# Moving small steps, loads and waits in the feed-forward part of a hybrid encoder layer, with the scan's narrow steps left on VectorE

### Which function is being tuned?

```python
def _trunk(x, ...):
        h = _rms_norm(x, norm_mix[i])
        q, k, v, g, u = jnp.split(h @ w_in[i], [...], axis=-1)
        ret = _retention(q, k, v, g, ret_gn_gain[i])      # 4 heads, both directions
        ssm = _s5(u, ...)                                 # complex diagonal scan, both directions, GLU
        x = x + jnp.concatenate([ret, ssm], axis=-1) @ w_out[i]
        h = _rms_norm(x, norm_ffn[i])
        x = x + _conv_ffn(h, w_up[i], conv_w[i], conv_b[i], w_down[i])
    return _rms_norm(x, norm_final)

def _conv_ffn(h, w_up, conv_w, conv_b, w_down):
    z = h @ w_up                                          # 1024 -> 2 x 2816
    zp = jnp.pad(z, ((0, 0), (1, 1), (0, 0)))
    z = zp[:, :-2] * conv_w[0] + zp[:, 1:-1] * conv_w[1] + zp[:, 2:] * conv_w[2] + conv_b
    val, gate = jnp.split(z, 2, axis=-1)
    return (jax.nn.gelu(gate) * val) @ w_down
```

### What was edited?

Seven edits. (1) The border column of the convolution goes to ScalarE: in the first half one more one-element activation per value or gate (last column times the first tap plus bias, into `zcarry`), in the second one 128x2 copy per unit and one more one-element activation each; the main activation writes one column less. VectorE loses L1416, L1421, L1427 and their waits, TensorE the waits on L1427. (2) The scan is dealt out by kind: two wide "in" instructions in a unit, then six narrow ones, 24 or 30 narrow ones behind the adds of the first two down tiles of a pass, the "carry" instructions behind those of tiles 3 to 6 and 9 to 12, all ahead of the final norm. (3) `U` is loaded into `ctab` (`Ubh`, the same 16 KB as the scanned state) once the last copy to `Fs` is done, ahead of the y stores of tiles 14 and 15; the reload of the tables into `ctab` in sequence 1 waits for the products that read `U`. (4) `pe_s5out` no longer waits for the last residual add before its first products, only before the first that reuse its banks. (5) ScalarE and VectorE wait there for the y store of tile 14 and the norm of tile 15 instead of three stores. (6) The early loads of the next sequence are spread: x tiles at i = 3, 5, 7 of the output projection, the rest at i = 9. (7) The down weights' two casting DMAs move to slot 5 of rounds 1 and 2 of sequence 1's heads.

The diff, without lines that only rename (`dve_scan` becomes `scan_step(eng, ...)`) and with less context:

```diff
--- before.py
+++ after.py
@@ -45,6 +45,14 @@
 FS_AT = {(3, 14): 0, (3, 15): 1, (3, 17): 2, (3, 18): 3, (4, 2): 4, (4, 3): 5, (4, 4): 6, (4, 5): 7}
+def scan_steps(kind):
+    return [(m, o) for m, (k, j) in enumerate(SCAN) if k == kind for o in range(4)]
+ACROSS_AT = {0: 12, 1: 12, 7: 12, 8: 18}
+CARRY_AT = {3: 8, 4: 8, 5: 8, 6: 4, 9: 8, 10: 8, 11: 8, 12: 4}
@@ -193,6 +201,7 @@
         Shm = ctab[:, 0:8192].bitcast(F32).rearrange("p (m j) -> p m j", m=32)
+        Ubh = ctab[:, 0:8192].rearrange("p (k g j) -> p k g j", k=2, g=32)
...
@@ -423,8 +431,8 @@
-        def sp_norm_ahead(sync, s):
-            for i in range(NX):
+        def sp_norm_ahead(sync, s, first=0):
+            for i in range(first, NX):
@@ -509,7 +517,7 @@
             if s == 1:
-                sync.wait_ge(*a_Fs[s, 7])
+                sync.wait_ge(*p_y[s, 15])
@@ -523,10 +531,14 @@
             for i in range(17):
-                if i == 1 and s < NSEQ - 1:
-                    sync.wait_ge(*v_mixs[s, 14])
-                    sync.wait_ge(*g_mixs[s, 15])
-                    sp_norm_ahead(sync, s + 1)
+                if s < NSEQ - 1 and i in (3, 5, 7):
+                    if i == 3:
+                        sync.wait_ge(*v_mixs[s, 14])
+                        sync.wait_ge(*g_mixs[s, 15])
+                    j = (i - 3) // 2
+                    sync.dma_start(out=xt[j], in_=x_d[s + 1, j * 128:(j + 1) * 128, :]).then_inc(*l_xt[j](s + 1, j))
+                if s < NSEQ - 1 and i == 9:
+                    sp_norm_ahead(sync, s + 1, 3)
@@ -605,10 +617,11 @@
                         sync.dma_start(out=WFr[r].rearrange("p g m -> p (g m)"), in_=s5far[:, r * 8192:(r + 1) * 8192]).then_inc(*l_wf[r](sc))
-            if sc is not None:
-                for c in range(2):
-                    sync.dma_start(out=Ub[:, :, c * 16:(c + 1) * 16, :].rearrange("p k g j -> p k (g j)"),
-                                   in_=ub_d.rearrange("p (k n) -> p k n", k=2)[:, :, c * 2048:(c + 1) * 2048]).then_inc(*l_ub[c](sc))
+                if i == 13 and sc is not None:
+                    sync.wait_ge(*a_Fs[sc, 7])
+                    for c in range(2):
+                        sync.dma_start(out=Ubh[:, :, c * 16:(c + 1) * 16, :].rearrange("p k g j -> p k (g j)"),
+                                       in_=ub_d.rearrange("p (k n) -> p k n", k=2)[:, :, c * 2048:(c + 1) * 2048]).then_inc(*l_ub[c](sc))
@@ -690,6 +703,8 @@
                             convert_wup(gpsimd, m // 2, m % 2)
+                    if s == 1 and hh in (1, 2) and n == 5:
+                        gpsimd.dma_start(out=wD[(hh - 1) * 1408:hh * 1408, :], in_=w_down_d[(hh - 1) * 1408:hh * 1408, :]).then_inc(*cv_dn(hh - 2))
@@ -733,9 +748,6 @@
         def pool_glu(gpsimd, s):
-            if s == 0:
-                for c in range(2):
-                    gpsimd.dma_start(out=wD[c * 1408:(c + 1) * 1408, :], in_=w_down_d[c * 1408:(c + 1) * 1408, :]).then_inc(*cv_dn(c - 1))
@@ -932,8 +944,8 @@
             if s > 0:
-                for i in (13, 14, 15):
-                    scalar.wait_ge(*st_y[i % 3][s - 1, i])
+                scalar.wait_ge(*st_y[14 % 3][s - 1, 14])
+                scalar.wait_ge(*v_yo[s - 1, 15])
@@ -997,8 +1009,17 @@
                         scalar.wait_ge(*g_aT[s, u - 2])
-                    scalar.activation(out=acc[u % 2][:, vg, p:p + HALF], in_=ph[u % 2 * 2 + vg], func=AF.Identity,
-                                      scale=cw[:, ch, 1:2], bias=cb[:, ch:ch + 1]).then_inc(*a_z(s, u, vg))
+                    z = ph[u % 2 * 2 + vg]
+                    if p == 0:
+                        scalar.activation(out=zcarry[:, c, vg:vg + 1], in_=z[:, HALF - 1:HALF], func=AF.Identity, scale=cw[:, ch, 0:1], bias=cb[:, ch:ch + 1])
+                        scalar.activation(out=acc[u % 2][:, vg, 0:HALF], in_=z, func=AF.Identity,
+                                          scale=cw[:, ch, 1:2], bias=cb[:, ch:ch + 1]).then_inc(*a_z(s, u, vg))
+                    else:
+                        if vg == 0:
+                            scalar.activation(out=acc[u % 2][:, :, 0], in_=cpart[:, c, :], func=AF.Copy)
+                        scalar.activation(out=acc[u % 2][:, vg, 1:2], in_=z[:, 0:1], func=AF.Identity, scale=cw[:, ch, 1:2], bias=zcarry[:, c, vg:vg + 1])
+                        scalar.activation(out=acc[u % 2][:, vg, 2:HALF + 1], in_=z[:, 1:HALF], func=AF.Identity,
+                                          scale=cw[:, ch, 1:2], bias=cb[:, ch:ch + 1]).then_inc(*a_z(s, u, vg))
...
@@ -1305,8 +1326,12 @@
-        def dve_scan(vector, s, hf, m, o):
+        def scan_done(s, hf, m):
+            return v_scan
+        def scan_step(eng, s, hf, m, o):
             kind, j = SCAN[m]
+            done = scan_done(s, hf, m)
...
@@ -1382,13 +1407,13 @@
             sc = s + 1 if s < NSEQ - 1 else None
-            left = [(hf, m, o) for hf in range(2) for m in range(len(SCAN)) for o in range(4)]
-            def scan(hf, n):
+            left = {(hf, kind): scan_steps(kind) for hf in range(2) for kind in ("in", "across", "carry")}
+            def scan(hf, kind, n):
                 for _ in range(n if sc is not None else 0):
-                    if left and left[0][0] == hf:
-                        h_, m, o = left.pop(0)
-                        dve_scan(vector, sc, h_, m, o)
+                    if left[hf, kind]:
+                        m, o = left[hf, kind].pop(0)
+                        scan_step(vector, sc, hf, m, o)
@@ -1400,10 +1425,12 @@
                     inst.then_inc(*v_x2(s, i))
-                    scan(p, 4)
+                    if i in ACROSS_AT:
+                        scan(p, "across", ACROSS_AT[i])
+                    if i in CARRY_AT:
+                        scan(p, "carry", CARRY_AT[i])
                     vector.scalar_tensor_tensor(out=x1[i % 3], in0=x1[i % 3], scalar=stat[:, 5, i:i + 1], in1=nfbc, op0=ALU.mult, op1=ALU.mult).then_inc(*v_yo(s, i))
-                    scan(p, 4 if p == 0 else 7)
@@ -1412,31 +1439,24 @@
                     vector.wait_ge(*a_z[s, u, vg])
-                    if p == 1 and vg == 0:
-                        vector.tensor_copy(out=A_[:, :, 0], in_=cpart[:, c, :]).then_inc(*v_set(s, u))
                                                 in1=A_[:, vg, p + 1:p + 1 + n], op0=ALU.mult, op1=ALU.add).then_inc(*v_c1(s, u, vg))
-                    if p == 1:
-                        vector.tensor_tensor(out=A_[:, vg, 1:2], in0=A_[:, vg, 1:2], in1=zcarry[:, c, vg:vg + 1], op=ALU.add).then_inc(*v_add(s, u, vg))
-                        vector.wait_ge(*v_add[s, u, vg])
                                                     in1=A_[:, vg, 0:n], op0=ALU.mult, op1=ALU.add).then_inc(*v_c2(s, u, vg))
-                        vector.tensor_copy(out=zlast[:, c, vg:vg + 1], in_=z[:, HALF - 1:HALF]).then_inc(*v_zl(s, u, vg))
                                                     in1=A_[:, vg, 0:HALF], op0=ALU.mult, op1=ALU.add).then_inc(*v_c2(s, u, vg))
-                if u == NCT - 1:
-                    vector.wait_ge(*v_zl[s, u, 1])
-                    vector.tensor_tensor(out=zcarry, in0=zlast, in1=cw[:, :, 0].rearrange("p (v c) -> p c v", v=2), op=ALU.mult).then_inc(*v_zc(s))
-                    vector.wait_ge(*g_aT[s, u])
-                    vector.wait_ge(*v_zc[s])
-                if 2 <= u < NCT:
-                    scan(0, 3)
-                if u >= NCT + 3:
-                    scan(1, 3)
+                if 2 <= u < 16:
+                    scan(0, "in", 2)
+                if 16 <= u < NCT:
+                    scan(0, "across", 6)
+                if NCT + 3 <= u < NCT + 17:
+                    scan(1, "in", 2)
+                if NCT + 17 <= u <= LASTU:
+                    scan(1, "across", 6)
@@ -1662,7 +1682,6 @@
             else:
-                tensor.wait_ge(*v_x2[s - 1, 15])
@@ -1681,8 +1700,9 @@
                         out = pbf(n % 4)[:, gg * 256:(gg + 1) * 256]
-                        tensor.matmul(out, lhsT=Ub[:, 0, g, :], rhs=WX[:, g, 128:384], start=True, stop=False)
-                        tensor.matmul(out, lhsT=Ub[:, 1, g, :], rhs=WX[:, g, 0:256], start=False, stop=False)
+                        U_ = Ub if s == 0 else Ubh
+                        tensor.matmul(out, lhsT=U_[:, 0, g, :], rhs=WX[:, g, 128:384], start=True, stop=False)
+                        tensor.matmul(out, lhsT=U_[:, 1, g, :], rhs=WX[:, g, 0:256], start=False, stop=False)
@@ -1692,6 +1712,8 @@
                             tensor.wait_ge(*a_yg[s, ct - 2, th])
+                        elif s > 0:
+                            tensor.wait_ge(*v_x2[s - 1, 15])
@@ -1750,8 +1772,6 @@
                         tensor.wait_ge(*v_c2[s, NCT - 1 if p == 0 else LASTU - 1, 1])
-                        if p == 0:
-                            tensor.wait_ge(*v_zl[s, NCT - 1, 1])
@@ -1782,8 +1802,6 @@
                         tensor.wait_ge(*v_c2[s, u - 2, vg])
-                        if u - 2 < NCT:
```

(2 more changed lines are left out.)

25 lines of the change are left out of this document (12 added, 13 removed).

### What does the profiler show before the change?

One profiled execution on the slowest core, in us unless ns is written; L12 is line 12 of the kernel. 1 busy time (PEld: TensorE's weight loads), 2 busy tenths in 40 slices (PEclk: granted clock), 3 DMA queues, 4 the chain that ended last, 5 costly groups with the idle time before them and its releaser, 6 DMA issues.

```text
span 3057.9 us, 40129 instructions; the slowest of 8 cores (3021.8 to 3057.9 us)
## 1 busy us (share of the span) xinstructions
PE 2512.8 (82%) x12936; PEld 1225.2 (40%) x12936; DVE 1900.3 (62%) x2671; ACT 1209.9 (40%) x1599; POOL 874.0 (29%) x975
## 2 busy tenths in 40 slices
PE   0287676658977899889978977799989979999998
PEld 0144333324533344334444543344433444444443
DVE  7944878236444596698535444596689535763762
ACT  1234334625445343234345444443234254441441
POOL 3002346212145232133112054332133111331330
PEclk9798988778988799999988998799999989999999
DMA  8348564698300532412488400441421554423212
GB/s 85 75 104 227 85 73 56 146 226 259 158 18 17 194 141 76 152 57 109 152 255 271 176 25 8 174 164 65 149 77 65 190 208 164 172 69 110 69 49 97
DMA packets 126058, 379.70 MB, mean 124 GB/s; under 512 B 20928, under 2 KB 59456, under 8 KB 110016
## 3 DMA queue, kind: packets, MB, share of 16 engines
q1 hardware_dynamic: 86320, 343.07, 32.5%
q0 software_dynamic: 39536, 34.07, 9.0%
HBM read 311.32 MB, written 119.26 MB: 141 GB/s over the span
## 4 chain that ended last, share of the span: by engine, by line
PE 63%; DVE 17%; issue 8%; ACT 5%; DMA 4%; another core or an unknown queue 1%; POOL 1%; DVEq 1%; SPq 0%; ACTq 0%; POOLq 0%
PE ph L1789 22%; PE ph L1768 14%; PE ph L1596 5%; PE ph L1727 5%; DVE big L1418 3%; PE ph L1539 3%; DVE big L1146 2%; PE ph L1506 2%; PE ph L1710 1%; ACT big L885 1%; DVE big L1296 1%; DVE big L1332 1%; DMA x_s<-big 1%; DVE big L1421 1%; PE ph L1479 1%
## 5 line engine op out<-in xcount | busy, mean ns | idle before, releaser
L1789 PE MATMUL ph<-big 128*128 128x512 bf16 x4224 | 966.3, 394 | 52.6 <-DVE big L1429 29.6
L1789 PEld LDWEIGHTS ph<-big 128*128 128x128 bf16 x4224 | 423.1, 101 | 594.6 <-issue 202.9
L1000 ACT ACTIVATE big<-ph,big 128x1024 f32<-128x1024 f32 x264 | 317.5, 1203 | 478.0 <-PE ph L1789 423.6
L1768 PE MATMUL ph<-big 128*128 128x512 bf16 x2112 | 460.5, 381 | 5.0 <-DVE big L1429 3.7
L1418 DVE SCALAR_TENSOR_TENSOR big<-ph,big 128x1023 f32<-128x1023 f32 x264 | 337.7, 1279 | 98.6 <-ACT big L1000 98.0
L1596 PE MATMUL ph<-big 128*128 128x512 bf16 x1152 | 310.1, 421 | 10.0 <-DVE big L1277 10.0
L1768 PEld LDWEIGHTS ph<-big 128*128 128x128 bf16 x2112 | 207.0, 98 | 257.9 <-issue 17.5
L754 POOL TENSOR_TENSOR big<-big 128x1023 bf16<-128x1023 f32 x66 | 157.2, 2382 | 346.0 <-ACT big L978 346.0
L715 POOL TENSOR_TENSOR big<-big 128x512 bf16<-128x512 f32 x96 | 129.3, 1347 | 399.6 <-DVE big L1277 399.3
L676 POOL TENSOR_SCALAR big<-big 128x1 f32<-128x1 f32 x144 | 43.4, 301 | 666.1 <-ACT big L985 374.5
L1277 DVE TENSOR_TENSOR big<-ph,big 128x512 f32<-128x512 f32 x192 | 128.2, 685 | 132.6 <-ACT big L873 116.0
(11 more groups left out here) (192 smaller groups left out, 3387.1 us busy)
## 6 DMA issues: line engine op xcount, KB each, us to landing
big<-wU_s SPq DMA_DIRECT2D x66, 1024.0 KB, 4.9
big<-x SPq DMA_DIRECT2D x96, 512.0 KB, 6.3
x_s<-big SPq DMA_DIRECT2D x48, 512.0 KB, 4.4
big<-x_s SPq DMA_DIRECT2D x48, 512.0 KB, 3.5
y<-big SPq DMA_DIRECT2D x48, 512.0 KB, 2.6
big<-wD_s SPq DMA_DIRECT2D x3, 5632.0 KB, 21.4
big<-s5sum_s SPq DMA_DIRECT2D x6, 2048.0 KB, 12.0
big<-s5far_s SPq DMA_DIRECT2D x6, 2048.0 KB, 12.8
```

The costliest lines, as they stand in the source:

```text
L1000: scalar.activation(out=acc[u % 2][:, vg, p:p + HALF], in_=ph[u % 2 * 2 + vg], func=AF.Identity, scale=cw[:, ch, 1:2], bias=cb[:, ch:ch + ...
L1768: inst = tensor.matmul(pbf(down_bank(i) + hf), lhsT=lhsT, rhs=wdn[:, c, hf * 512:(hf + 1) * 512], start=c == 0, stop=c == NCT - 1)
L1789: inst = tensor.matmul(ph[u % 2 * 2 + vg][:, hf * 512:(hf + 1) * 512], lhsT=wup[n % NWU][:, kt, vg, (c % 2) * 128:(c % 2 + 1) * 128], rhs= ...
```

### What were the times without the change?

| | us |
|---|---|
| three timed runs | 3047.98, 3192.75, 3236.86 (median 3192.75) |
| profiled execution, its own time | 3059.73 |
| span of its slowest core (core 6) | 3057.9 |
| spans of all cores | 3021.8 to 3057.9 |
| TensorE, VectorE, ScalarE, GpSimd busy | 2512.8, 1900.3, 1209.9, 874.0 |

### What happened to the run time?

New time over old: 0.967, so faster.

The changed kernel runs in 2952.57 us (median of 2940.89, 2952.57 and 2956.09), the kernel before in 3047.98 and 3053.24 beside it: a ratio of 0.967, 95% interval 0.9605 to 0.9735. The forecast was 2979, range 2938 to 3020.

A forecast was written before the change was run, and what follows sets the result against it. VectorE, held by GpSimd, was taken to bound the second half, with TensorE's seam waits and slowed output projections next; 32 + 28 + 11 + 10 = 81 us off 3059.7 gave 2979 us, range 2938 to 3020.

The forecast's parts named there:

- Second half of the feed-forward part: Units 26 on, sequences 0 and 1: VectorE stops setting the pace, 18 units fall to 129.8 us; 32 us gained.
- the unit of 9.82 us: Second half: VectorE's unit from one L1416 to the next, with L1416 taking 2.03 us during GpSimd's product.
- The output weights: Output projection of sequence 0: TensorE's 28.81 us wait for its weights goes once the casting DMAs move; 28 us gained.
- The second rival: Sequence 1's heads: their weight loads are held up by the conversions, 15 us in each of two rounds; 3009 us, chance 0.08.
- `U`: Seams behind the two scanning feed-forward parts: U is loaded earlier, 5.5 us saved twice; 11 us gained.
- The early loads: First two output projections: spreading the next sequence's loads saves half the excess, 5 us each; 10 us gained.
- The first half: First half of the feed-forward part: stays as it is, as TensorE is busy there without a gap; no gain.
- The first, GpSimd still holding the scan's steps: Second half: GpSimd's product still stretches VectorE's scan instructions, unit back at 8.1 us, 32 us lost; 3011 us, chance 0.12.
- The clock: Third rival, all 132 units: granted clock falls to 0.84, a unit costs 8.07 us, 114 us lost; 3093 us, chance 0.05.
- fourth rival: Transfers quicker than thought: U lands behind the last down product, projections run as the third; 2950 us, chance 0.13.

The follow-up runs named there:

- undo_border: The changed kernel with the convolution's border column put back on VectorE, scan dealing kept as changed; 2990.9 us, ratio 0.979 to before.
- undo_deal: The changed kernel with the scan dealt as before (three steps in every unit, the rest in the final norm), border column on ScalarE; 2979.4 us, ratio 0.975.
- undo_convert: The changed kernel with the two casting transfers of the down weights back at the first sequence's gated product; 2984.1 us, ratio 0.977.
- undo_u: The changed kernel with U loaded after the last y store, TensorE's last-residual wait ahead of the S5 outputs and the table reload in its old place; 2960.6 us.
- deal_split: undo_deal with GpSimd's product in the first half cut into pieces of 1, 128 and 894 columns; 2949.7 us, ratio 0.966 to before.

### Why was the prediction right where it was, and where not?

**Second half of the feed-forward part** (forecast 32, measured 39 by the stages, and 18.5 and 19.4 on the 18 units of the slowest cores). The mechanism is the one that was given, and undo_border gives back 36 of it alone. But the unit of 9.82 us that the prediction showed is not the rule, and the pattern did not lock in: of the 18 units of sequence 0 on core 6 the copy L1416 took 2.0 us in four, one of the adds L1421 took 0.9 to 2.0 in nine, and in five neither was held for more than half a microsecond. The time that they were held comes to 21 us over the 18 units, near the 18.5 gained. One wide step fewer, which the forecast counted as 0.81 us of the unit, gave nothing: undo_deal has three and the same pace. What was mis-sized is the unit: 127.3 / 18 = 7.07 us at a clock of 0.98, where 7.21 at 0.95 had been taken.

**The output weights** (28; measured 24, as the stage's median; on core 6, from which the 28.81 came, the stage went from 43.6 to 15.0). undo_convert gives back 26. The second rival did not come: no conversion was in flight for more than 29.3 us, less than the 33 that the forecast set as its bound. The heads' loads did get slower, to 9.4 us on core 6, but they are wanted a round later, and no TensorE waited for one.

**`U`** (11; measured 14, of which undo_u gives back 11.6). The term was right. The 2 us that remain may go with the border column: undo_border makes this stage 2.5 and 3.7 us longer, as the last unit then holds up the down pass.

**The early loads** (10; measured 2 the other way). This step failed. The prediction saw that the bytes nearly fill the transfers and took half of the excess all the same. It also read the excess on core 6: 10.7 and 10.3 us there, 10.3 and 4.8 by the medians of the eight cores. Taking the loads away removes the excess; spreading them removes none of it and probably adds 3 to 5 us to each projection. On core 2 VectorE still waits 8.29 us for an x1 store, 53 us into the projection, where on core 6 before it was 22:

```profile
1570.80 1.29 DVE L1392 TENSOR_TENSOR big<-ph,big 128x512 f32<-128x512 f32 x2 [8.29 <-DMA x_s<-big]
```

**The first half** ("stays as it is: TensorE is busy there without a gap"; measured 24 us). This is the step that was wrong in kind. It rested on one core, and on the one where the gap could not be seen. Stretches of the kernel before on core 6 and on core 2, then core 2's waits of TensorE from 1030 to 1190 us (total, times, longest), and one third step there beside GpSimd's product:

```profile
1023.00:1192.00 169.00, 169.00 (x737) 74.42 (x738) 139.02 (x192) 78.29 (x71) 56.01 (x45) 0.94 0.40 140
```

```profile
1025.00:1195.00 170.00, 158.50 (x705) 70.69 (x718) 150.56 (x189) 75.44 (x69) 58.15 (x44) 0.98 0.39 138
...
PE ph L1789 <- DVE big L1427: 10.8, 6, 2.4
...
1076.08 2.38 POOL L754 TENSOR_TENSOR big<-big 128x1023 bf16<-128x1023 f32 x1 [6.47 <-ACT big L978]
1076.35 2.66 DVE L1338 TENSOR_TENSOR big<-big 128x512 f32<-128x512 f32 x1
```

On core 6 the granted clock was 0.94 over the stretch, and at that pace VectorE kept up: from 1030 us on no scan step of core 6 takes more than 1.0 us in this half. On core 2, at 0.98, seven take 2.65 to 2.84 us, because the third wide step of a unit fell behind GpSimd's product, and TensorE stood still six times for up to 2.4 us. All four cores of that die show these waits. The dealing removes it, as undo_deal (24 us back) and deal_split (gone again with a shorter first product) show. That cores 4 to 7 also fall to 160 to 163 us needs the clock too, which is 1.00 there after the change against 0.92 to 0.95 before; why it was lower in that one execution is open.

**The rivals.** The first, GpSimd still holding the scan's steps, was the right mechanism in the wrong half: two wide steps are through before GpSimd begins, as the prediction had it; in the first half the third is not. The Trainium skill, "SBUF — State Buffer", Who interferes with whom, says that whichever of the two is issued first keeps the port for its whole instruction and the other is blocked until then; the traces agree in both directions, 2.69 us for a 0.69 us step behind a 2.35 us product, and 0.91 for a 0.46 us product behind a step. The row that the prediction held beside this rule, 2.03 us, is a copy that reads one operand from SBUF; the instructions there that read two are the adds of one element, and they were held for up to 2.0 us as well. By the rule "alone" as the prediction read it, the second half would not have gained; what that reading left out is the order of issue. The clock did not fall: 0.98 in units 26 to 43 with TensorE busy throughout.

**The number.** The forecast was for an execution like the profiled one before. Against that one the median core's last product comes 112 us earlier (3035.8 to 2923.6), where 81 were forecast. The two failed terms have opposite signs, 24 too little and 12 too much. With 7 more from the second half, 3 more from `U`, 4 less from the output weights, 4 from the last feed-forward part, where only the clock differs, and 3 from the heads' stage, that is 25 of the 31 us; the rest isn't assigned, as medians of stages don't add up exactly. The measured 2952.57 lies below the 2960 to 3000 that the prediction gave the forecast itself, where it had put its fourth rival (2950). That rival did not come: TensorE still waits 10.17 and 8.12 us for `U`, and the first two projections are still 6 to 8 us longer than the third. Without the 24 us of the first half, which no term or rival had, the time would be about 2977. Even that nearness to 2979 would be luck in part, as the second half, `U` and the last part gave 14 more than their terms and so made up for the early loads.

### What carries over to other kernels?

Read a stage on a core of each die before costing an edit there at nothing: an engine that is busy without a gap at a lower clock hides the wait that appears at full clock. Where VectorE and GpSimd both read SBUF, look at which instruction comes first and how long it is; cutting a long GpSimd product so that a short piece leads, or keeping VectorE's two-input steps few enough to end before it, removed the stall here at no cost in work. Where DMA nearly fills a stretch, don't count on a gain from moving loads inside it: here spreading them gave nothing and probably cost some microseconds. Compare such a stretch only between cores at the same granted clock.

### What did the runs show of the hardware that was not expected?

VectorE's additions with one operand in PSUM kept 1.27 to 1.29 us in every unit, beside GpSimd's products or not, while additions with both operands in SBUF that started during a product were held for as long as it had left to run, down to one element: 1.57 us for 128x1, 2.69 for 128x512. Which of the two is delayed goes by the order and by what leads: a step 0.2 us behind a product of 1023 columns took 2.0 us longer, one 0.01 us behind a product of one column 0.03 us, and then the next product waited.

Two casting transfers from DRAM to DRAM kept a 2 MB load of another queue, issued ahead of them, from landing for 60.1 to 65.3 us (9.5 without them). Loads of 0.25 MB beside one conversion landed in 2.7 to 9.4 us (medians by core and round), against 2.6 without.

Cores that run the same program at nearly the same mean clock (0.932 to 0.942) end up to 20 us apart in the changed kernel, and the heads' stage alone differs by 7 us; a single edit of 10 us shows in its stage and can vanish in the slowest core.
